# Eighteen of the 22 down k-tiles of each feed-forward stage by Strassen's seven products, on one core of a Trainium2

## The chip, the cores and the metric

One Trainium2 chip, of which the kernel uses one core. The metric is device time in microseconds of one execution. Five engines work beside each other: TensorE (PE; its weight loads are PEld), VectorE (DVE), ScalarE (ACT), GpSimd (POOL) and SyncE (SP), which here issues all transfers. The program gives each engine a list of its own instructions, and an instruction in it can name semaphores whose values it waits for.

## The reference

Two transformer blocks of two layers each, 512 tokens of width 1024, all in float32. Twelve stages follow each other; each one ends in a matrix product that is added to the running x. The four that matter here are the feed-forward stages, the third, sixth, ninth and twelfth:

```python
def conv_ffn(x, w_up, conv_k, conv_b, w_down):
    S = x.shape[1]
    h = x @ w_up
    r = CONV_W // 2
    hp = jnp.pad(h, ((0, 0), (r, r), (0, 0)))
    h = sum(hp[:, j:j + S] * conv_k[j] for j in range(CONV_W)) + conv_b
    a, b = jnp.split(h, 2, axis=-1)
    return (jax.nn.gelu(a, approximate=False) * b) @ w_down
...
def swiglu(xn, w_gate, w_up, w_down):
    return (jax.nn.silu(xn @ w_gate) * (xn @ w_up)) @ w_down
```

The hidden width is 2816, which is 22 tiles of 128. The first block has `conv_ffn` (a three-tap convolution over the tokens, GELU), the second `swiglu`. Both multiply 512 x 1024 by 1024 x 5632 (the up products) and 512 x 2816 by 2816 x 1024 (the down product).

## The kernel before

Every float32 product is made of three products of rounded parts: an operand a is kept as a high part ah (ScalarE copies it in the type fp32r) and a low part al (VectorE: a minus ah), and TensorE adds ah·bh, ah·bl and al·bh in PSUM. So each product of a 128x128 tile with a 128x512 tile is three matmuls.

`Script.build` writes one list of items (`mm`, `split`, `ev`, ...), and each engine's program is made by walking that list and taking what is its own. The order of the list is thus the order of every engine's queue.

Weights come in units of at most 1024 columns (two k-tiles of 512). `sync_program` loads a unit into one of three raw buffers (`wr`, 512 KB); `split` makes its high part on ScalarE (`wh`) and its low part on VectorE (`wl`, event `w_lo`) in one of NR = 5 slots. `prefetch` puts the split of unit j into the list when unit j-4 is taken up, and ScalarE waits there until TensorE has done with unit j-5, whose slot it takes (event `used`).

PSUM is used as eight banks. `take` hands out the bank that has been free longest, `give` returns it, and the first matmul into a bank waits for whatever last read it (`begin`).

A feed-forward stage (`ffn`) makes its hidden width two tiles at a time. An up product (`ups`) multiplies four column tiles (two of either half) by all tokens: four units of 24 matmuls, four banks. Behind it, in the first block, ScalarE and VectorE apply the taps (L1592, L2033, L2036), GELU and the product of the halves (L2043); the result is split into `ah` and `al`, which hold 12 tiles of the hidden width. After six up products `residual` runs the down product of the first ten tiles, after five more that of the other twelve, each for two halves of 512 output columns and four tiles of 128 tokens, in four banks; each bank's sum is added to x by VectorE (L1992, L1995).

## Time and profile before

| | us |
|---|---|
| three runs | 3466.55 to 3467.74, median 3467.57 |
| span of the profiled execution, first to last instruction | 3464.9 |
| TensorE busy in it | 3404.4 |
| VectorE busy in it | 1870.3 |
| ScalarE busy in it | 1401.5 |

A time of its own for the profiled execution isn't listed; its span lies 2.7 us below the median of the runs. The busy times say which engine is full; the chain that ended last says what the end waited for; the timeline shows single instructions with the idle time before them and what ended it.

### The profile page before, as it was taken

Reading aid. Unit: us, or ns where it says so; the run is one execution under the profiler, and the core shown is the slowest. Engines: PE = TensorE matmul, PEld = TensorE weight load, DVE = VectorE, ACT = ScalarE, POOL = GpSimd, SP = SyncE. Lnnn points to the kernel's source line nnn. Section 1 sums busy time; section 2 is a strip of 40 time slices with the busy share of each in tenths; the row PEclk is TensorE's granted clock in tenths of the full one; section 3 lists DMA queues with packets and bytes.
Section 4 is the critical chain, followed back from the end, with each engine's and each line's share of the span. In section 5 each row is a group of like instructions: output and inputs, shape, how many; then the busy total and the mean of one; then the engine's idle time right before and its main releaser. Section 6 shows DMA issues by size and latency. Waiting matters only on the chain.

```text
span 3464.9 us, 41693 instructions
## 1 busy us (share of the span) xinstructions
PE 3404.4 (98%) x16871; PEld 2849.4 (82%) x16871; DVE 1870.3 (54%) x3030; ACT 1401.5 (40%) x2489; POOL 252.1 (7%) x319
## 2 busy tenths in 40 slices
PE   9999999999999999999999999999999999999999
PEld 8888888888888888888888777888888887888887
DVE  5644566646565545676455695553333696543332
ACT  4543233424235333334243554544232565543231
POOL 1300210000032002000001020100000000100000
PEclk9999999999999999999999999999999999999999
DMA  4111342322331123423232222412222302313222
GB/s 160 56 55 62 109 158 73 104 97 92 98 105 60 49 86 114 141 68 103 98 98 77 75 71 90 132 57 96 98 97 98 104 28 90 105 55 108 95 96 79
DMA packets 89330, 315.13 MB, mean 91 GB/s; under 512 B 10673, under 2 KB 11441, under 8 KB 88625
## 3 DMA queue, kind: packets, MB, share of 16 engines
q1 hardware_dynamic: 89136, 312.46, 27.4%
q8 instruction: 133, 2.18, 0.3%
q14 instruction: 61, 0.49, 0.0%
HBM read 308.23 MB, written 4.19 MB: 90 GB/s over the span
## 4 chain that ended last, share of the span: by engine, by line
PE 88%; DVE 7%; ACT 2%; POOL 2%; issue 1%; DMA 0%; SPq 0%; DVEq 0%; ACTq 0%; POOLq 0%
PE bk L1182 76%; PE bk L1276 3%; PE bk L1240 2%; PE bk L1250 1%; PE bk L1196 1%; DVE ar L2165 1%; DVE wl L1792 1%; DVE st L2163 1%; PE bk L1367 1%; PE bk L1365 1%; PE bk L1366 1%; POOL x L2354 1%; POOL st L2286 1%; DVE x L1821 0%; DMA wr<-in_wpk 0%
## 5 line engine op out<-in xcount | busy, mean ns | idle before, releaser
L1182 PE MATMUL bk<-xh,wh 128*128 128x512 f32 (+1 forms) x2216 | 837.8, 378 | 5.1 <-DVE xl L1805 5.1
L1182 PE MATMUL bk<-xh,wl 128*128 128x512 f32 (+1 forms) x2216 | 830.3, 375 | 0.0
L1182 PE MATMUL bk<-xl,wh 128*128 128x512 f32 (+1 forms) x2216 | 829.6, 374 | 0.0
L1792 DVE TENSOR_TENSOR wl<-wr,wh 128x1024 fp32r<-128x1024 f32 (+1 forms) x372 | 449.4, 1218 | 660.7 <-ACT wh L1438 659.7
L1438 ACT ACTIVATE wh<-wr 128x1024 fp32r<-128x1024 f32 (+1 forms) x372 | 385.8, 1046 | 706.4 <-PE bk L1182 653.6
L1182 PEld LDWEIGHTS bk<-xh,wh 128*128 128x128 f32 x2216 | 417.5, 188 | 78.6 <-DVE wl L1798 3.8
L1182 PEld LDWEIGHTS bk<-xh,wl 128*128 128x128 f32 x2216 | 417.2, 188 | 75.3
L1182 PEld LDWEIGHTS bk<-xl,wh 128*128 128x128 f32 x2216 | 417.6, 188 | 72.0
L1182 PE MATMUL bk<-wh,ah 128*128 128x512 f32 x1184 | 466.6, 394 | 4.5 <-DVE al L2250 2.9
L1182 PE MATMUL bk<-wh,al 128*128 128x512 f32 x1184 | 461.7, 390 | 0.0
L1182 PE MATMUL bk<-wl,ah 128*128 128x512 f32 x1184 | 461.3, 390 | 0.0
L1798 DVE SCALAR_TENSOR_TENSOR wl<-wr,par,wh 128x512 fp32r<-128x512 f32 (+1 forms) x360 | 249.4, 738 | 308.2 <-ACT wh L1444 306.9
L1444 ACT ACTIVATE wh<-wr,par 128x512 fp32r<-128x512 f32 (+1 forms) x360 | 236.1, 708 | 335.8 <-PE bk L1182 328.8
L1182 PE MATMUL bk<-wh,xh 128*128 128x512 f32 (+1 forms) x768 | 295.6, 385 | 6.3 <-DVE wl L1792 6.3
L1182 PE MATMUL bk<-wh,xl 128*128 128x512 f32 (+1 forms) x768 | 289.4, 377 | 0.0
L1182 PE MATMUL bk<-wl,xh 128*128 128x512 f32 (+1 forms) x768 | 289.2, 377 | 0.0
L1182 PEld LDWEIGHTS bk<-wh,ah 128*128 128x128 f32 x1184 | 222.5, 188 | 51.9 <-issue 3.6
L1182 PEld LDWEIGHTS bk<-wh,al 128*128 128x128 f32 x1184 | 222.4, 188 | 46.5
L1182 PEld LDWEIGHTS bk<-wl,ah 128*128 128x128 f32 x1184 | 222.6, 188 | 45.5 <-issue 0.7
L2286 POOL TENSOR_SCALAR st<-st 128x1 f32<-128x1 f32 (+3 forms) x97 | 48.6, 502 | 2434.6 <-DVE st L1814 988.3
L1276 PE MATMUL bk<-ar 128*128 128x64 f32 (+2 forms) x1168 | 176.1, 286 | 11.9 <-ACT ar L1531 7.6
L1182 PEld LDWEIGHTS bk<-wh,xh 128*128 128x128 f32 x768 | 146.9, 191 | 34.1 <-DVE wl L1792 6.7
(276 smaller groups left out, 4095.5 us busy)
## 6 DMA issues: line engine op xcount, KB each, us to landing
wr<-in_wpk SPq DMA_DIRECT2D x540, 512.0 KB, 3.4
gb<-in_ln_g SPq DMA_DIRECT2D x6, 512.0 KB, 4.5
gb<-in_ln_b SPq DMA_DIRECT2D x6, 512.0 KB, 6.0
ar<-in_xT SPq DMA_DIRECT2D x8, 256.0 KB, 6.5
wr<-in_wpk SPq DMA_DIRECT2D x8, 256.0 KB, 6.0
ar<-in_memT SPq DMA_DIRECT2D x2, 1024.0 KB, 5.0
x<-in_x SPq DMA_DIRECT2D x4, 512.0 KB, 5.3
park<-x SPq DMA_DIRECT2D x4, 512.0 KB, 6.2
```

The lines of the kernel that those rows point to most:

```text
L1182: i = pe.e.matmul(dst, lw, rw, start=g not in opened, stop=end)
L1196: i = pe.e.transpose(ps[:, tile(q)], src[:, tile(j + q)], ident)
L1240: ins = pe.e.matmul(ps[:, 0:w], lw, rw, start=q == 0, stop=q == len(pairs) - 1)
L1250: ins = pe.e.transpose(ps[:, tile(q)], src[:, tile(q)], ident)
L1276: ins = pe.e.matmul(ps[:, col:col + A.dv], src[:, tile(q)], val, start=q == 0, stop=k == k1 - 1)
L1365: pe.e.matmul(ps[:, :], dh, oh[:, j:j + 512], start=j == 0, stop=False)
L1366: pe.e.matmul(ps[:, :], dh, ol[:, j:j + 512], start=False, stop=False)
L1438: act.e.activation(m.wh[:, s, 0:nk * cols], m.wr[:, r, 0:nk * cols], ACT.Copy) \
L1444: act.e.activation(m.wh[:, s, a], m.wr[:, r, a], ACT.Copy, scale=m.p(gain[0], gain[1] + kk, 1)) \
L1792: dve.e.tensor_tensor(m.wl[:, s, a], m.wr[:, r, a], m.wh[:, s, a].bitcast(F32), ALU.subtract) \
L1798: i = dve.e.scalar_tensor_tensor(m.wl[:, s, a], m.wr[:, r, a], m.p(gain[0], gain[1] + kk, 1), m.wh[:, s, a].bitcast(F32), ALU.mult, ALU.su ...
L2286: pool.e.tensor_scalar(out, var, scale, eps, ALU.mult, ALU.add).then_inc(*ev.up("pool_ev"))
```

## The change

Two neighbouring hidden tiles make a pair: 512 tokens x 256. A pair's part of the down product is cut into 2 x 2 blocks on either side: two halves of the tokens by two k-tiles on the left, two k-tiles by two halves of the output on the right. Instead of eight products of such blocks, seven are made (Winograd's form of Strassen's scheme), of sums and differences of the blocks. Nine of the eleven pairs are treated so, in three phases of three pairs; the last two pairs (k-tiles 18 to 21) go the old way in `last_pairs`.

- On the left, `comb` makes four sums of 256 columns a pair on VectorE, and a pair's split has 1792 columns in place of 1024 (`hid_hi`, `hid_lo`).
- On the right, the raw blocks of three pairs are loaded as three transfers of 1024 KB (`down_load`) into `wd`. `combo` makes four differences of 512 columns a pair there, in place, on VectorE, and each of the seven right sides is split: two units a product, of two pairs (1024 columns) and one pair (512 columns).
- `smm` multiplies a unit by the two tiles of 128 tokens of a half: 12 or 6 matmuls. A product's sum over the phase's three pairs lies in two banks, its home: products 1, 6 and 7 add up in home a, 5 and 3 in b, 2 has c and 4 has d.
- `sev` adds a home's two banks to the part or the two parts of x that need that sum; the next product of the same home waits for it (`AFTER`). Homes c, b, a and d are given back after products 2, 3, 7 and 4.
- A phase's seven products stand inside the up product of the next pair: seven units after its second unit, seven after its third. Since the up product has four banks and homes a and c two each, home b takes the banks that home c gives back.

```diff
+LEFT = {1: 0, 5: 4, 2: 2, 6: 5, 3: 6, 7: 1, 4: 3}
+RIGHT = {1: 0, 5: 1, 2: 2, 6: 1, 3: 3, 7: 0, 4: 2}
+COMBO = {5: "T1", 6: "T2", 7: "T3", 4: "T4"}
+ORDER = (1, 2, 5, 6, 3, 7, 4)
+HOME = {1: "a", 6: "a", 7: "a", 5: "b", 3: "b", 2: "c", 4: "d"}
+PART = {1: ((0, 0),), 5: ((1, 1),), 2: ((0, 0),), 6: ((0, 1),), 3: ((0, 1),), 7: ((1, 1), (1, 0)), 4: ((1, 0),)}
+AFTER = {6: 1, 7: 6, 3: 5}
...
+class Seven:
...
+    def __init__(self, si, ph, pairs):
+        self.si, self.ph, self.pairs = si, ph, tuple(pairs)
+        self.chunks = [self.pairs[:2]] + ([self.pairs[2:]] if len(pairs) > 2 else [])
+        self.slot, self.home = {}, {}
...
-        n = len(self.units) if self.total is None else self.total
-        while self.split < min(i + 1 + LOOK, self.rel + NR, n):
+        units = self.plan or self.units
+        while self.split < min(i + 1 + LOOK, self.rel + NR, len(units)):
+            if units[self.split][0] == "seven":
+                _, F, q, c = units[self.split]
+                for pair in F.chunks[c] if q in COMBO else ():
+                    self.add("combo", F, COMBO[q], pair)
             self.add("split", self.split)
             self.split += 1
...
+    def seven(self, F):
+
+
+        n = len(F.chunks)
+        for q in ORDER:
+            if HOME[q] not in F.home:
+                F.home[HOME[q]] = [self.take(), self.take()]
+            for c in range(n):
+                F.slot[q, c] = self.use(("seven", F, q, c))
+                self.add("smm", F, q, c)
+                self.rel += 1
+                self.prefetch(F.slot[q, c])
+                if c < n - 1:
+                    yield
+            for tt in range(2):
+                self.add("sev", F, q, tt)
+                if q in (2, 3, 7, 4):
+                    self.give(F.home[HOME[q]][tt])
+            yield
...
+
+
+        halves = [Gemm(si, "res", (hf, False, True), 4, ((name, (l, 18), hf * 512, hf * 512 + 512),), "hid", "T", 4,
+                       base=18) for hf in range(2)]
...
-        for m in range(0, 12, 2):
-            drive((ups(m), 1))
-        drive((self.residual(si, down, [l, 0], 10, "hid", norm=False), 1))
-        for m in range(12, 22, 2):
-            drive((ups(m), 1))
-        drive((self.residual(si, down, [l, 10], 12, "hid", first=False, base=10), 1))
+        def made(pair, seven=None, per=(0, 0, 0, 0), after=0, loads=None):
+            for step, _ in enumerate(ups(2 * pair)):
+                if loads is not None and step in (1, 2, 3):
+                    self.add("down_load", *loads, 3 * loads[0].ph + step - 1, l)
+                if seven is None:
+                    if self.soon:
+                        self.add(*self.soon.pop(0))
+                elif step < 2 and pair % 3 == 0 and self.soon:
+                    self.add(*self.soon.pop(0))
+                for _ in range(per[step] if seven else 0):
+                    next(seven, None)
+            if pair < 9:
+                self.add("comb", si, pair)
+            self.soon += [("hid_hi", si, pair), ("hid_lo", si, pair)]
+
+        F = [Seven(si, ph, range(3 * ph, 3 * ph + 3)) for ph in range(3)]
+        made(0)
+        made(1, loads=(F[0], None))
+        made(2)
+        for ph in range(3):
+            products = self.seven(F[ph])
+            pair = 3 * ph + 3
+            made(pair, products, (0, 7, 7, 0))
+            if ph < 2:
+                made(pair + 1)
+                drive((products, 1))
+                made(pair + 2, loads=(F[ph + 1], F[ph]))
...
+        while self.soon:
+            self.add(*self.soon.pop(0))
+        drive((self.last_pairs(si, down, l), 1))
...
+        self.wd = u(4096, 6144).rearrange("p (q b c) -> p q b c", q=3, b=4)
+        self.zx = [u(10368 + 768 * q, 768) for q in range(2)]
+        self.hh, self.hl = (a[:, :, :].rearrange("p k s -> p (k s)") for a in (self.ah, self.al))
...
+    def smm(F, q, c):
+        j = F.slot[q, c]
+        pe.wait_ge(*ev["w_lo", j])
+        for tt in range(2):
+            g = F.home[HOME[q]][tt]
+            ps = bk[sc.bank[g]]
+            if g not in opened:
+                begin(g)
+            if q in AFTER:
+                pe.wait_ge(*ev["sev", F.si, F.ph, AFTER[q], tt])
+            for kk, pair in enumerate(F.chunks[c]):
+                pe.wait_ge(*ev["hid", F.si, pair])
+                a = slice(tt * 128, tt * 128 + 128)
+                hh, hl = (m.hid(side, pair, LEFT[q], 256)[:, a] for side in (m.hh, m.hl))
+                wh, wl = (side[:, j % NR, kk * 512:kk * 512 + 512] for side in (m.wh, m.wl))
+                whole = c == len(F.chunks) - 1 and kk == len(F.chunks[c]) - 1
+                for n, (lw, rw) in enumerate(((hh, wh), (hh, wl), (hl, wh))):
+                    i = pe.e.matmul(ps[:, :], lw, rw, start=g not in opened, stop=whole and n == 2, skip_group_check=True)
+                    opened.add(g)
+            names = [("grp7", F.si, F.ph, q, tt)] if whole else []
+            if tt:
+                names.append(("used", j))
+            if names:
+                i.then_inc(*ev.up("mm", *names))
...
+    def split_seven(j):
+        _, F, q, c = sc.units[j]
+        act.wait_ge(*ev["used", j - NR])
+        for pair in F.chunks[c]:
+            act.wait_ge(*ev[(COMBO[q], F.si, pair) if q in COMBO else ("d_sw", F.si, pair)])
+        n = F.at(c)[1]
+        act.e.activation(m.wh[:, j % NR, 0:n * 512].rearrange("p (k c) -> p k c", k=n), m.right(F, q, c), ACT.Copy) \
+            .then_inc(*ev.up("w_hi", ("w_hi", j, 0)))
...
+    def hid_hi(si, pair):
+        if pair >= 3:
+            act.wait_ge(*ev["grp7", si, pair // 3 - 1, 4, 1])
...
+        act.wait_ge(*ev["comb", si, pair])
+        act.e.activation(m.hid(m.hh, pair, 0, 1024), m.z(si, pair), ACT.Copy)
+        act.e.activation(m.hid(m.hh, pair, 4, 768), m.zx[pair % 2], ACT.Copy) \
+            .then_inc(*ev.up("x_hi", ("hid_hi", si, pair)))
...
+    def split_seven(j):
+        _, F, q, c = sc.units[j]
+        n = F.at(c)[1]
+        part = lambda a: a[:, j % NR, 0:n * 512].rearrange("p (k c) -> p k c", k=n)
+        dve.wait_ge(*ev["w_hi", j, 0])
+        dve.e.tensor_tensor(part(m.wl), m.right(F, q, c), part(m.wh).bitcast(F32), ALU.subtract) \
+            .then_inc(*ev.up("w_lo", ("w_lo", j)))
+
+    def comb(si, pair):
+        z, zx = heads(m.z(si, pair), 4), heads(m.zx[pair % 2], 3)
+        for p in range(2):
+            dve.wait_ge(*ev["prod", si, 2 * pair + p])
+        if pair >= 2:
+            dve.wait_ge(*ev["hid", si, pair - 2])
+        dve.e.tensor_tensor(zx[:, 0, :], z[:, 1, :], z[:, 3, :], ALU.add).then_inc(*ev.up("dve_ev"))
+        own()
+        dve.e.tensor_tensor(zx[:, 1, :], zx[:, 0, :], z[:, 0, :], ALU.subtract).then_inc(*ev.up("dve_ev"))
+        dve.e.tensor_tensor(z[:, 1, :], z[:, 0, :], z[:, 1, :], ALU.subtract).then_inc(*ev.up("dve_ev"))
+        own()
+        dve.e.tensor_tensor(zx[:, 2, :], z[:, 2, :], zx[:, 1, :], ALU.subtract) \
+            .then_inc(*ev.up("dve_ev", ("comb", si, pair)))
...
+    def hid_lo(si, pair):
+        dve.wait_ge(*ev["hid_hi", si, pair])
+        i = dve.e.tensor_tensor(m.hid(m.hl, pair, 0, 1024), m.z(si, pair), m.hid(m.hh, pair, 0, 1024).bitcast(F32),
+                                ALU.subtract)
+        if pair >= 9:
+            i.then_inc(*ev.up("x_lo", ("hid", si, pair)))
+            return
+        dve.e.tensor_tensor(m.hid(m.hl, pair, 4, 768), m.zx[pair % 2], m.hid(m.hh, pair, 4, 768).bitcast(F32),
+                            ALU.subtract).then_inc(*ev.up("x_lo", ("hid", si, pair)))
...
+    def combo(F, name, pair):
+        w = m.wd[:, F.pairs.index(pair)]
+        dst, x, y = {"T1": (1, 1, 0), "T2": (1, 3, 1), "T3": (0, 1, 0), "T4": (2, 2, 1)}[name]
+        if name == "T1":
+            dve.wait_ge(*ev["d_sw", F.si, pair])
+        else:
+            dve.wait_ge(*ev["w_lo", F.slot_of({"T2": 5, "T3": 1, "T4": 2}[name], pair)])
+            dve.wait_ge(*ev["T1" if name == "T2" else "T2", F.si, pair])
+        dve.e.tensor_tensor(w[:, dst, :], w[:, x, :], w[:, y, :], ALU.subtract) \
+            .then_inc(*ev.up("dve_ev", (name, F.si, pair)))
...
+    def sev(F, q, tt):
+        ps = bk[sc.bank[F.home[HOME[q]][tt]]]
+        dve.wait_ge(*ev["grp7", F.si, F.ph, q, tt])
+        names = [("sev", F.si, F.ph, q, tt)]
+        if q in (2, 3, 7, 4):
+            names.append(("free", F.home[HOME[q]][tt]))
+        for n, (half, hf) in enumerate(PART[q]):
+            t = 2 * half + tt
+            xs = m.x[:, t, hf * 512:hf * 512 + 512]
+            marks = names if n == len(PART[q]) - 1 else []
+            own()
+            if F.si < 6 and F.ph == 0 and (q in (1, 5, 6) or (q, hf) == (7, 0)):
+                i = dve.e.scalar_tensor_tensor(xs, xs, ALPHA, ps[:, :], ALU.mult, ALU.add)
+            else:
+                i = dve.e.tensor_tensor(xs, xs, ps[:, :], ALU.add)
+            i.then_inc(*ev.up("dve_ev", *marks))
...
+    def down_load(F, before, pair, l):
+        n = F.pairs.index(pair)
+        if before is None:
+            sp.wait_ge(*ev["act", F.si, 0])
+        else:
+            sp.wait_ge(*ev["w_lo", before.slot_of(4, before.pairs[n])])
+        sp.e.dma_start(m.wd[:, n].rearrange("p b c -> p (b c)"), ins["wdn"][(F.si // 6 * 2 + l) * 9 + pair, :, :]) \
+            .then_inc(*ev.up(f"d_sw{n}", ("d_sw", F.si, pair), by=16))
 
```

**VectorE, first phase of the first feed-forward stage.** Before, the down product of this stage stands on VectorE as weight splits (L1792) and additions to x (L1992), four of these after each half:

```order
L1792 TENSOR_TENSOR wl<-wr,wh 128x1024 [waits w_hi] x5
L1992 SCALAR_TENSOR_TENSOR x<-x,bk 128x512 [waits dve_ev,mm] x4
L1792 TENSOR_TENSOR wl<-wr,wh 128x1024 [waits w_hi] x5
L1992 SCALAR_TENSOR_TENSOR x<-x,bk 128x512 [waits dve_ev,mm] x4
L1792 TENSOR_TENSOR wl<-wr,wh 128x1024 [waits w_hi] x4
```

Now, from the first difference of the phase on: L2028 is `combo`, L1993 the split of a right side, L2043 and L2045 are `sev` (for product 1 and product 2), L2057 is the split of the up product's third unit. The unit split in the first L1993 row is product 5's first:

```order
L2028 TENSOR_TENSOR ar<-ar 128x512 [waits d_sw0]
L2028 TENSOR_TENSOR ar<-ar 128x512 [waits d_sw1]
L1993 TENSOR_TENSOR wl<-ar,wh 128x1024 [waits w_hi]
L2028 TENSOR_TENSOR ar<-ar 128x512 [waits d_sw2]
L1993 TENSOR_TENSOR wl<-ar,wh 128x512 [waits w_hi]
L2043 SCALAR_TENSOR_TENSOR x<-x,bk 128x512 [waits dve_ev,mm] x2
L2028 TENSOR_TENSOR ar<-ar 128x512 [waits w_lo]
L2028 TENSOR_TENSOR ar<-ar 128x512
L1993 TENSOR_TENSOR wl<-ar,wh 128x1024 [waits w_hi]
L2057 TENSOR_TENSOR wl<-wr,wh 128x1024 [waits w_hi]
L2045 TENSOR_TENSOR x<-x,bk 128x512 [waits dve_ev,mm] x2
```

Between the last splits and the additions that end a product there now stand the differences and splits of units that come later in TensorE's order, and the third unit of the up product; the additions for product 2 are the last of these rows.

**TensorE, the same phase.** Before, a step of the down product goes through the four banks in turn, two k-tiles each (numbers are banks), and waits for a bank at its first use:

```order
L1182 MATMUL bk5<-wh,ah 128x512 [waits x_lo]
L1182 MATMUL bk5<-wl,ah 128x512
L1182 MATMUL bk5<-wh,al 128x512
L1182 MATMUL bk4<-wh,ah 128x512 [waits dve_ev]
L1182 MATMUL bk4<-wl,ah 128x512
L1182 MATMUL bk4<-wh,al 128x512
L1182 MATMUL bk4<-wh,ah 128x512
```

Now, the end of product 2 (home c, banks 0 and 1) and the beginning of product 5 (home b, the same banks):

```order
L1369 MATMUL bk1<-wh,ah 128x512
L1369 MATMUL bk1<-wl,ah 128x512
L1369 MATMUL bk1<-wh,al 128x512
L1369 MATMUL bk0<-wh,ah 128x512 [waits dve_ev,w_lo]
L1369 MATMUL bk0<-wl,ah 128x512
L1369 MATMUL bk0<-wh,al 128x512
L1369 MATMUL bk0<-wh,ah 128x512
L1369 MATMUL bk0<-wl,ah 128x512
L1369 MATMUL bk0<-wh,al 128x512
L1369 MATMUL bk1<-wh,ah 128x512 [waits dve_ev]
```

The first matmul of product 5 waits on VectorE (`dve_ev`) for bank 0, which product 2 has filled six matmuls before, and the seventh for bank 1.

**ScalarE, before the second phase's products.** Before, behind an up product: the hidden tiles' high parts (L1602), four weight copies (L1438), the next up product's taps (L1592) and GELU (L1597):

```order
L1602 ACTIVATE ah<-ar 128x512 [waits dve_ev] x2
L1438 ACTIVATE wh<-wr 128x1024 [waits d_w0]
L1438 ACTIVATE wh<-wr 128x1024 [waits mm,d_w1]
L1438 ACTIVATE wh<-wr 128x1024 [waits mm,d_w2]
L1438 ACTIVATE wh<-wr 128x1024 [waits mm,d_w0]
L1592 ACTIVATE ar<-bk,par 128x512 [waits x_lo,mm] x2
L1597 ACTIVATE ar<-ar 128x512 [waits dve_ev]
```

Now, at the pair before the second phase: a weight copy (L1650), the hidden pair's high parts (L1636, L1637), a second weight copy, the copies for product 1's two units (L1623), the taps of the pair (L1805) and GELU (L1810):

```order
L1650 ACTIVATE wh<-wr 128x1024 [waits d_w0]
L1636 ACTIVATE ah<-ar 128x1024 [waits dve_ev]
L1637 ACTIVATE ah<-ar 128x768
L1650 ACTIVATE wh<-wr 128x1024 [waits mm,d_w1]
L1623 ACTIVATE wh<-ar 128x1024 [waits d_sw1,d_sw0,mm]
L1623 ACTIVATE wh<-ar 128x512 [waits d_sw2,mm]
L1805 ACTIVATE ar<-bk,par 128x512 [waits x_lo,mm]
L1805 ACTIVATE ar<-bk,par 128x512 [waits mm]
L1810 ACTIVATE ar<-ar 128x512 [waits dve_ev]
```

The two copies for product 1 wait for the phase's three loads (d_sw0 to d_sw2) and stand ahead of the taps. On SyncE these three loads stand together behind the up weights' load that waits for the second weight copy's low part.

## Rows read from the trace of the kernel before

**Rows 1.** The page's head and two engines of its first part.

```profile
span 3464.9 us, 41693 instructions
PE 3404.4 (98%) x16871; PEld 2849.4 (82%) x16871; DVE 1870.3 (54%) x3030; ACT 1401.5 (40%) x2489; POOL 252.1 (7%) x319
```

**Rows 2.** Chain in order of time, first and last of four feed-forward stages.

```profile
591.37 348.00 PE bk L1182 x1590
...
3109.95 351.71 PE bk L1182 x1608
```

**Rows 3.** Window inside the first feed-forward stage; columns as named.

```profile
core 0: us, PE busy (x) PEld busy (x) DVE busy (x) ACT busy (x) POOL busy (x), PEclk, DMA share, GB/s
627.70:932.00 304.30, 304.30 (x1344) 252.11 (x1344) 158.80 (x191) 108.22 (x132) 0.00 (x0) 1.00 0.30 97
```

**Rows 4.** Timeline of TensorE: start, length, instruction, an up product and a down unit.

```profile
605.97 0.40 PE L1182 MATMUL bk<-xh,wh 128*128 128x512 f32 x1
742.00 0.39 PE L1182 MATMUL bk<-wh,ah 128*128 128x512 f32 x1
747.44 0.39 PE L1182 MATMUL bk<-wh,ah 128*128 128x512 f32 x1
```

**Rows 5.** Groups by line and shape, VectorE and ScalarE: mean ns after the bar.

```profile
L1792 DVE TENSOR_TENSOR wl<-wr,wh 128x1024 fp32r<-128x1024 f32 x364 | 444.0, 1229 | 654.2 <-ACT wh L1438 653.2
L2043 DVE TENSOR_TENSOR ar<-ar 128x512 f32<-128x512 f32 x44 | 28.5, 688 | 0.8
L1992 DVE SCALAR_TENSOR_TENSOR x<-x,bk 128x512 f32<-128x512 f32 x48 | 32.9, 686 | 10.0 <-PE bk L1182 7.3
L1798 DVE SCALAR_TENSOR_TENSOR wl<-wr,par,wh 128x512 fp32r<-128x512 f32 x352 | 247.7, 748 | 308.2 <-ACT wh L1444 306.9
L1921 DVE COPY ar<-bk 128x256 f32<-128x256 f32 x50 | 20.8, 417 | 6.2 <-PE bk L1250 5.9
L1438 ACT ACTIVATE wh<-wr 128x1024 fp32r<-128x1024 f32 x364 | 380.8, 1055 | 699.2 <-PE bk L1182 653.6 <-DMA wr<-in_wpk 45.5
L1602 ACT ACTIVATE ah<-ar 128x512 fp32r<-128x512 f32 x44 | 27.2, 633 | 51.8 <-DVE ar L2043 51.8
```

**Rows 6.** Timeline of VectorE behind one up product of the first stage.

```profile
624.81 0.74 DVE L2033 SCALAR_TENSOR_TENSOR ar<-bk,par,ar 128x511 f32<-128x511 f32 x1
...
630.72 1.29 DVE L2043 TENSOR_TENSOR ar<-ar 128x512 f32<-128x512 f32 x2
632.12 1.29 DVE L2048 TENSOR_TENSOR al<-ar,ah 128x512 fp32r<-128x512 f32 x2
```

**Rows 7.** Timeline of all engines: one weight unit handed on.

```profile
742.26 1.06 ACT L1438 ACTIVATE wh<-wr 128x1024 fp32r<-128x1024 f32 x1 [4.38 <-PE bk L1182]
...
743.35 1.23 DVE L1792 TENSOR_TENSOR wl<-wr,wh 128x1024 fp32r<-128x1024 f32 x1 [0.47 <-ACT wh L1438]
...
744.60 0.33 SPq L2395 DMA_DIRECT2D wr<-in_wpk  x1
```

**Rows 8.** The page's part on transfers: size, median us to landing.

```profile
wr<-in_wpk SPq DMA_DIRECT2D x540, 512.0 KB, 3.4
ar<-in_memT SPq DMA_DIRECT2D x2, 1024.0 KB, 5.0
```

**Rows 9.** Timeline of TensorE where it resumes after idling; idle in brackets.

```profile
5.67 0.79 PE L1182 MATMUL bk<-wh,xh 128*128 128x512 f32 x1 [5.67 <-DVE wl L1792]
...
10.95 0.63 PE L1182 MATMUL bk<-wh,xh 128*128 128x512 f32 x1
...
2031.17 0.63 PE L1333 MATMUL bk<-cst,ar 128*128 128x128 f32 x4 [2.49 <-DVE ar L2108]
...
2886.24 0.47 PE L1182 MATMUL bk<-wh,ah 128*128 128x512 f32 x1 [2.48 <-DVE al L2250]
```

**Rows 10.** Windows of TensorE behind two pauses: length, busy, clock, DMA share, GB/s.

```profile
2031.20:2037.20 6.00, 6.00 (x22) 0.72 0.11 44
2886.20:2892.20 6.00, 5.55 (x23) 1.00 0.34 98
```

More of the change, by code:

```diff
@@ L193, in __init__ @@
         self.last_gate, self.last_branch, self.conv_g = {}, {}, None
+        self.soon = []
         self.build()
+        self.raws = [j for j, d in enumerate(self.units) if d[0] != "seven"]
+        self.raw = {j: r for r, j in enumerate(self.raws)}
     def add(self, *item):
@@ new lines, in last_pairs, with part, finish @@
+    def last_pairs(self, si, name, l):
+        halves = [Gemm(si, "res", (hf, False, True), 4, ((name, (l, 18), hf * 512, hf * 512 + 512),), "hid", "T", 4,
+                       base=18) for hf in range(2)]
+        self.last_res = halves[1]
+        def part(t, u):
+            for G in halves:
+                if u == 0:
+                    G.grp.append(self.take())
+                    if t == 0:
+                        G.unit[0] = self.use((0, 2, G.pieces, None))
+                elif t == 0:
+                    G.unit[1] = self.use((2, 2, G.pieces, None))
+                self.add("mm", G, u, [t], None, t == NT - 1)
+                if t == NT - 1:
+                    self.rel += 1
+                    self.prefetch(G.unit[u])
+        def finish(t):
+            if si == 11:
+                for hf, G in enumerate(halves):
+                    self.add("ev", G, t)
+                    self.give(G.grp[t])
+                    self.add("store", hf, t)
+                return
+            self.add("ev", halves[0], t)
+            self.give(halves[0].grp[t])
+            if t < 2:
+                self.close(si, t)
+            elif t == 2:
+                self.turn_x(si, 0)
+                self.leave(2)
+        for t in range(2):
+            part(t, 0)
+        yield
+        for t in range(2):
+            part(t, 1)
+            finish(t)
+            yield
+        for t in range(2, NT):
+            for u in range(2):
+                part(t, u)
+            finish(t)
+            yield
+        if si != 11:
+            late = [("ln", si, 2), ("turn", si, 2), ("norm", si, 3)] if si in (2, 5) else \
+                [("ln", si, 2), ("norm", si, 3), ("turn", si, 2)]
+            self.rest = [("turn", si, 1)] + late + [("turn", si, 3)]
@@ L605, in ups @@
             return self.gemm(G, self.ev(G), head=m == 0)
[L606 to L611 removed]
+        def made(pair, seven=None, per=(0, 0, 0, 0), after=0, loads=None):
[3 more added lines that the diff above has]
+                if seven is None:
+                    if self.soon:
+                        self.add(*self.soon.pop(0))
[19 more added lines that the diff above has]
+            else:
+                held, self.soon = self.soon, []
+                steps = ups(2 * pair + 2)
+                for step in range(4):
+                    next(steps)
+                    if step < 2:
+                        for _ in range(3):
+                            next(products, None)
+                    if step == 1:
+                        drive((products, 1))
+                        self.soon = held
+                    elif self.soon:
+                        self.add(*self.soon.pop(0))
+                drive((steps, 1))
+                self.soon += [("hid_hi", si, 10), ("hid_lo", si, 10)]
+        while self.soon:
+            self.add(*self.soon.pop(0))
+        drive((self.last_pairs(si, down, l), 1))
     def mixer2(self):
@@ L1455, in rms @@
         else:
-            act.wait_ge(*ev["res", si, 1, t])
+            for hf in range(2):
+                act.wait_ge(*ev["res", si, hf, t])
         if t >= 2 and si > 5:
@@ L2407, in split @@
     def split(j):
-        if j + NRAW < len(sc.units):
+        if j in sc.raw and sc.raw[j] + NRAW < len(sc.raws):
             sp.wait_ge(*ev["w_lo", j])
-            weights(j + NRAW)
+            weights(sc.raw[j] + NRAW)
     def row(name, l, n):
```

98 lines of the change are left out of this document (54 added, 44 removed).

## The prediction

> **What bounds the kernel now.** I read the page's head first, then the chain of work that ended last in order of time, then windows and the timeline inside the feed-forward stages. TensorE is busy for 98% of the span and VectorE for 54% [rows 1]. In each of the four feed-forward stages the chain is one unbroken piece of matmuls on TensorE, 348 to 352 us long [rows 2]: nothing is waited for there, so the stage costs what its matmuls cost. A down unit of 24 matmuls takes 5.44 us from its first to the next one's first [rows 4], 0.2267 us a matmul; an up product of 96 takes 21.76 us. VectorE is busy for 159 of 304 us there and ScalarE for 108, at full clock [rows 3]. A matmul less is therefore 0.2267 us less, as long as nothing new makes TensorE wait.
>
> **What is removed.** 18 k-tiles by 2 output halves by 4 token tiles by 3 are 432 matmuls a stage; 9 pairs by 7 products by 2 token tiles by 3 are 378. That is 54 less a stage, 18 less in each of 12 phases (4.08 us a phase), 216 in all: **-49.0 us**. The last four k-tiles stay as they were.
>
> **What VectorE gets.** Per phase, with the rows for one operation [rows 5]: seven splits of 1024 and seven of 512 columns (1.23 and 0.69) are 13.4 us, twelve differences of 512 (as L2043, 0.69) 8.3, sixteen additions to x (0.69) 11.0: 32.7 us beside products that take TensorE 126 matmuls, 28.6 us. So during the products VectorE has more to do than TensorE. Over a stage it still fits; what decides is who waits inside a phase, and there the order of VectorE's queue counts. Between a difference and the split made of it also stands a copy on ScalarE, and VectorE stands still meanwhile, since the split is next in its queue. A hand-over is short: the copy starts 0.26 us after the next unit's first matmul, VectorE 0.03 us after the copy's end, the next load 0.02 us after VectorE's [rows 4, 7].
>
> **The wait at product 5.** Product 5's banks are those of product 2, so its first matmul waits until VectorE has added product 2's first bank to x. TensorE comes there 36 matmuls (8.16 us) after the start of product 1, which I call T. When is VectorE there? I follow its queue in the first phase of a `conv_ffn` stage. The taps begin 2.9 us before their up product ends (605.97 + 21.76 = 627.73 against 624.81 [rows 4, 6]); two more units (10.88 us) follow up to T, so they begin at T-13.8, and the products of the halves are done 7.2 us later, at T-6.6 [rows 6]. Then, with 0.03 us a hand-over and 0.1 us off where two of a kind follow each other:
>
> The four sums of 256 columns (0.417 each at most [rows 5]) end at T-5.0. Product 2's first split ends at -3.8. Its second split waits for a copy that stands behind the hidden pair's copies on ScalarE (1792 columns, 1.9 us, then 0.6): it ends at -1.8. The hidden pair's low parts (1792 columns, 2.05 us) end at +0.25. Two differences: 1.5. Copy and split of product 5's first unit: 2.6, 3.8. Difference, copy, split for its second: 4.4, 5.1, 5.75. Two additions for product 1: 7.2. Two differences, copy, split for product 6: 8.45, 9.55, 10.75. The split of the up product's third unit: 11.9. The first addition for product 2: **T+12.6**. TensorE waits from 8.16, **4.5 us**, more than the 4.08 us that the phase saves. Rows for 256 and 768 columns from an arena to itself aren't in the trace; between nothing saved and 0.1 us each, and with the pairs' overlap between 0 and 0.1 us, the chain ends between T+11.5 and T+13.5.
>
> After that TensorE sets the pace again. Product 4 takes the banks of home b and waits for product 3's additions; by the same walk these are there 0.3 us before TensorE, and the up product's fourth unit and the next up product's banks come in time too.
>
> In a `swiglu` stage the pair's work behind the up product is two multiplications, so VectorE is early, and the copy for product 5's first unit has to wait until TensorE has left the unit five before it (T+0.26). From there: splits at 2.5 and 4.45, two additions 5.9, differences 7.15, product 6's split 9.4, two scaled splits for the up unit (0.75 each [rows 5]) 10.85, first addition 11.55: a wait of **3.4 us**, in all three phases.
>
> **The loads of the second and third phase** of a `conv_ffn` stage. They stand on SyncE behind the load that waits for the second unit's low part of the up product; VectorE makes that behind the taps of the pair before, 10.2 us after the up product's start. Then come 512 KB and three times 1024 KB. 512 KB land in 3.4 us and 1024 KB in 5.0 [rows 8], so each further 512 KB costs 1.6: the second 1024 KB are there at about 20 us, the third at about 23. ScalarE's copies for product 1 wait for them, and the pair's first tap stands behind these: it starts at about 23 in place of 18 us, **5 us late** (bounds 0, if transfers overlap better, and 8). All of VectorE's queue up to the addition for product 2 moves by that: TensorE waits 2.6 us for the hidden pair and 6.9 at product 5, 9.5 us in the phase. In the first phase the loads come a whole up product earlier, and in `swiglu` the late copies meet slack (0.9 us late, hidden by the T+0.26 above).
>
> **After the last up product** `last_pairs` needs the eleventh pair after 24 matmuls (5.44 us); taps, products, copy and split give it 6.7 us after the up product's end in `conv_ffn`: 1.3 us. In the tail VectorE has one more addition a tile, hidden behind 24 matmuls a tile in place of 18.
>
> **The clock.** Behind a pause of 2.49 us the granted clock went to half (1.2 GHz): in the 6 us after it the mean was 0.72, 1.7 us lost. Behind one of 2.48 us it stayed at 1.00 [rows 9, 10]. At the program's start, after 5.67 us of waiting, the first twelve matmuls took 5.28 us, 2.6 more than at 0.2267 [rows 4, 9]. So a pause of these lengths costs between 0 and 2.6 us more. I take 1.5 after 3.4 us, 2.0 after 4.5, 2.6 after 6.9. The Trainium skill ("TensorE: Matmul & The Clock Gate", section "What's actually happening") says that the array's clock is low by default and that activity keeps it up. By that rule none of the 12 pauses would go unpunished; the two rows of equal length show that it isn't so sharp here.
>
> **Sum.** `conv_ffn`, a stage: waits 4.5 + 9.5 + 9.5 + 1.3 = 24.8, clock 2.0 + 2.6 + 2.6 = 7.2. `swiglu`: waits 10.2, clock 4.5. Twice both: 93.4 us lost, 49.0 gained: **+44 us**. Made against the span, 3464.9 + 44 = 3509; the median lies 2.7 above the span, so **3512 us**.
>
> **Rivals.**
> - *Faster, about 3421:* VectorE reaches product 2's addition before TensorE needs it, and the matmuls saved are all gained. For it: VectorE has 145 us to spare in the stage. Against it: it would have to come 4.4 us (3.4 in `swiglu`) earlier, which is a third of the queue from T-5 on; half of that would bring about 3470. It decides at one point, the first matmul of product 5.
> - *Loads in time, about 3490:* the 5 us of the later phases vanish in four phases (20 us, and about 2 of clock). It speaks for it that TensorE's work gives SyncE 10 us; against it the 3.5 MB in a row.
> - *The clock stays up, about 3489:* the 2.48 us row speaks for it, the other two against it.
> - *Both of these, about 3467*: no change that can be measured (I take 0.2%, 7 us, for that).
> - *More waits, about 3550:* the 0.3 us in front of product 4 don't hold. Each further us a phase is 12 us, and a second fall of the clock comes with it.
> - *The change doesn't do what it says:* TensorE's list is 216 rows shorter, so this falls away.
>
> **How the numbers follow.** The forecast as summed: 0.45 (3500 to 3530). Loads in time or clock up, one of them: 0.27. More waits: 0.10. No change: 0.06. Faster: 0.12. The range goes from 3462, where the faster case begins, to 3552. Slower by over 0.2%: 0.45 + 0.27 + 0.10 = 0.82.
>
> **What would show it.** In the profile after: TensorE idle 12 times, each time ended by VectorE's addition (L2043 or L2045), 4 to 5 us in the first phase of a `conv_ffn` stage, 7 in the later ones after a shorter wait for the hidden pair's low parts (L2017), 3 to 4 in `swiglu`; a granted clock of 0.5 for some us behind them; ScalarE waiting for the load of `wd` at L1623. If there are no waits at those additions, or they are under 2 us, the prediction is wrong at its core; if only the wait for the loads is missing, by 22 us.

## The result, and the profile after

The changed kernel takes 3535.65 us (median of four runs, 3534.43 to 3536.64), 1.0198 times the kernel before (95% interval 1.0184 to 1.0213). The forecast was 3512, inside a range of 3462 to 3552. The span of the profiled execution grew by 67.7 us, from 3464.9 [rows 1]:

```profile
span 3532.6 us, 42102 instructions
...
PE 3391.4 (96%) x16655; PEld 2827.4 (80%) x16655; DVE 2204.3 (62%) x3566; ACT 1476.4 (42%) x2577; POOL 252.6 (7%) x319
```

TensorE has 216 matmuls less, and the list of its waits by line and releaser has three rows of over 1 us that the kernel before had not, and one that has grown (the second last; 6.4 us in 7 waits before; us in total, times, longest):

```profile
PE bk L1369 <- DVE x L2045: 55.8, 12, 6.7
PE bk L1344 <- DVE al L2012: 14.8, 4, 5.4
PE bk L1344 <- DVE xl L2070: 9.0, 9, 1.6
...
PE bk L1369 <- DVE al L2017: 4.6, 4, 1.3
```

Twelve waits for an addition to x (`sev`), one a phase; four for a hidden pair's low part inside the phases, and four for one in front of the last pairs; `xl` is the low part of a tile of x in front of a stage. TensorE's timeline where it resumes, in the first `conv_ffn` stage and, from 2480 on, in the first `swiglu` stage:

```profile
672.26 0.47 PE L1369 MATMUL bk<-wh,ah 128*128 128x512 f32 x1 [4.39 <-DVE x L2045]
763.94 0.47 PE L1369 MATMUL bk<-wh,ah 128*128 128x512 f32 x1 [1.31 <-DVE al L2017]
776.39 0.77 PE L1369 MATMUL bk<-wh,ah 128*128 128x512 f32 x1 [6.74 <-DVE x L2045]
869.04 0.47 PE L1369 MATMUL bk<-wh,ah 128*128 128x512 f32 x1 [1.11 <-DVE al L2017]
881.49 0.77 PE L1369 MATMUL bk<-wh,ah 128*128 128x512 f32 x1 [6.75 <-DVE x L2045]
941.82 0.77 PE L1344 MATMUL bk<-wh,ah 128*128 128x512 f32 x1 [5.38 <-DVE al L2012]
...
2480.44 0.47 PE L1369 MATMUL bk<-wh,ah 128*128 128x512 f32 x1 [3.34 <-DVE x L2045]
2577.91 0.76 PE L1369 MATMUL bk<-wh,ah 128*128 128x512 f32 x1 [3.35 <-DVE x L2045]
2676.93 0.76 PE L1369 MATMUL bk<-wh,ah 128*128 128x512 f32 x1 [3.34 <-DVE x L2045]
2733.85 0.47 PE L1344 MATMUL bk<-wh,ah 128*128 128x512 f32 x1 [2.01 <-DVE al L2012]
```

A matmul takes 0.39 us at full clock; those rows that show 0.77 began at half. Windows of 6 us behind some of these pauses:

```profile
core 0: us, PE busy (x) PEld busy (x) DVE busy (x) ACT busy (x) POOL busy (x), PEclk, DMA share, GB/s
672.30:678.30 6.00, 6.00 (x19) 4.74 (x20) 2.23 (x4) 1.72 (x3) 0.00 (x0) 0.72 0.29 91
776.40:782.40 6.00, 6.00 (x14) 4.75 (x15) 1.93 (x3) 1.15 (x2) 0.00 (x0) 0.50 0.27 87
881.50:887.50 6.00, 6.00 (x20) 4.81 (x21) 2.26 (x4) 1.74 (x3) 0.00 (x0) 0.72 0.28 87
941.90:947.90 6.00, 6.00 (x18) 4.73 (x19) 2.19 (x2) 0.74 (x1) 0.00 (x0) 0.64 0.28 87
...
2577.95:2583.95 6.00, 6.00 (x20) 4.84 (x21) 2.28 (x4) 1.80 (x3) 0.00 (x0) 0.73 0.27 90
2480.50:2486.50 6.00, 6.00 (x27) 4.96 (x28) 3.72 (x6) 2.33 (x3) 0.00 (x0) 1.00 0.32 90
```

What the clock took in such a window is 6 us times one minus the mean clock: 1.7, 3.0, 1.7 and 2.2 us in this stage, 8.5 together, and nothing behind the pause that ended at 2480.44, where 27 matmuls stand in place of 20. The same windows in the other stages give 8.2, 4.9 and 6.7, in all 28.3 us.

Two of the predicted mechanisms can be read directly. VectorE's queue in front of the first wait (the additions for product 2 are the last row; their first ends at 672.11, and TensorE goes on 0.15 us later):

```profile
666.66 1.29 DVE L2028 TENSOR_TENSOR ar<-ar 128x512 f32<-128x512 f32 x2
669.15 1.22 DVE L1993 TENSOR_TENSOR wl<-ar,wh 128x1024 fp32r<-128x1024 f32 x1 [1.20 <-ACT wh L1623]
670.30 1.22 DVE L2057 TENSOR_TENSOR wl<-wr,wh 128x1024 fp32r<-128x1024 f32 x1
671.43 1.47 DVE L2045 TENSOR_TENSOR x<-x,bk 128x512 f32<-128x512 f32 x2
```

And the loads of `wd` in front of the second phase: SyncE issues the three at 737.58, ScalarE's two copies wait for them, and the pair's first tap stands behind the second copy (SyncE's, ScalarE's and VectorE's timelines):

```profile
737.58 1.38 SPq L2661 DMA_DIRECT2D ar<-in_wdn  x3
...
745.97 1.06 ACT L1623 ACTIVATE wh<-ar 128x1024 fp32r<-128x1024 f32 x1 [10.05 <-DMA ar<-in_wdn]
748.40 0.63 ACT L1623 ACTIVATE wh<-ar 128x512 fp32r<-128x512 f32 x1 [1.37 <-DMA ar<-in_wdn]
748.94 1.43 ACT L1805 ACTIVATE ar<-bk,par 128x512 f32<-128x512 f32 x2
...
749.74 0.75 DVE L2298 SCALAR_TENSOR_TENSOR ar<-bk,par,ar 128x511 f32<-128x511 f32 x1
```

### The profile page after: what moved, and what is told of

Same layout as the page of the kernel before. It is cut to its first block and busy times, and to the rows that moved or that the text cites. A ratio compares the mean times of both kernels' runs of the same rounds, so it can differ in the third digit from the quotient of the medians.

```text
span 3532.6 us, 42102 instructions
## 1 busy us (share of the span) xinstructions
PE 3391.4 (96%) x16655; PEld 2827.4 (80%) x16655; DVE 2204.3 (62%) x3566; ACT 1476.4 (42%) x2577; POOL 252.6 (7%) x319
## 5 line engine op out<-in xcount | busy, mean ns | idle before, releaser
L2057 DVE TENSOR_TENSOR wl<-wr,wh 128x1024 fp32r<-128x1024 f32 (+1 forms) x300 | 361.0, 1212 | 320.0 <-ACT wh L1650 318.9
L1650 ACT ACTIVATE wh<-wr 128x1024 fp32r<-128x1024 f32 (+1 forms) x300 | 309.9, 1043 | 341.9 <-PE bk L1344 259.1
L1623 ACT ACTIVATE wh<-ar 128x1024 fp32r<-128x1024 f32 (+1 forms) x168 | 142.0, 845 | 473.2 <-DVE ar L2028 197.6
L1993 DVE TENSOR_TENSOR wl<-ar,wh 128x1024 fp32r<-128x1024 f32 (+1 forms) x168 | 161.0, 958 | 258.8 <-ACT wh L1623 258.6
L1344 PE MATMUL bk<-wh,ah 128*128 128x512 f32 x608 | 246.8, 406 | 19.0 <-DVE al L2012 14.8
L1369 PE MATMUL bk<-wh,ah 128*128 128x512 f32 x504 | 206.2, 409 | 60.4 <-DVE x L2045 55.8
L1344 PE MATMUL bk<-wh,al 128*128 128x512 f32 x608 | 241.4, 397 | 0.0
L1344 PE MATMUL bk<-wl,ah 128*128 128x512 f32 x608 | 241.0, 396 | 0.0
L1369 PE MATMUL bk<-wl,ah 128*128 128x512 f32 x504 | 204.1, 405 | 0.0
L1369 PE MATMUL bk<-wh,al 128*128 128x512 f32 x504 | 203.7, 404 | 0.0
```

The lines of the kernel that those rows point to most:

```text
L1344: i = pe.e.matmul(dst, lw, rw, start=g not in opened, stop=end)
L1369: i = pe.e.matmul(ps[:, :], lw, rw, start=g not in opened, stop=whole and n == 2, skip_group_check=True)
L1623: act.e.activation(m.wh[:, j % NR, 0:n * 512].rearrange("p (k c) -> p k c", k=n), m.right(F, q, c), ACT.Copy) \
L1650: act.e.activation(m.wh[:, s, 0:nk * cols], m.wr[:, r, 0:nk * cols], ACT.Copy) \
L1993: dve.e.tensor_tensor(part(m.wl), m.right(F, q, c), part(m.wh).bitcast(F32), ALU.subtract) \
L2057: dve.e.tensor_tensor(m.wl[:, s, a], m.wr[:, r, a], m.wh[:, s, a].bitcast(F32), ALU.subtract) \
```

## Experiments

Theory: TensorE waits at single places, and each wait comes from what stands ahead of one instruction in VectorE's or SyncE's queue, so each can be moved away by itself. Rival: VectorE has too much to do beside the products, and a wait taken away at one place comes back at the next. The medians below stand beside 3535.65; each ratio is to the kernel before, run beside that kernel.

**1. The additions for product 2 early.** A mark is taken before product 2's first unit, and its two additions are put into the list there:

```diff
+            early = len(self.items) if q == 2 else early
...
-                self.add("sev", F, q, tt)
+                self.items.insert(early + tt if q == 2 else len(self.items), ("sev", F, q, tt))
```

> The additions for product 2 stand in VectorE's queue directly behind those for product 1, ahead of product 6's two differences and split and of the up product's third unit; nothing else changes. Theory (the order of VectorE's queue makes the wait at product 5): the wait goes to 0 to 0.5 us in the first phase of a conv_ffn stage and in swiglu, and from 6.7 to about 2.1 us in the later phases of conv_ffn, where the late loads stay. Waits fall from 75 to about 30 us, and the clock gives back some 15 to 20: about 3472 us (3462 to 3485). Rival (VectorE has too much to do beside the products): the same time is waited for a little later, at product 6, 3 or 4, and the kernel stays at 3520 to 3536 us.

Measured: 3511.43 us, ratio to the kernel before 1.0124 (1.0109 to 1.0139). Of the 64 us that I expected, 24 came. The wait at product 5 is down to 0.19 us in the first phase of `conv_ffn` and in `swiglu`, but product 4, which takes home b's banks from product 3, now waits (TensorE's timeline, then VectorE's around product 2's additions):

```profile
694.27 0.47 PE L1369 MATMUL bk<-wh,ah 128*128 128x512 f32 x1 [2.42 <-DVE x L2045]
...
666.74 1.48 DVE L2043 SCALAR_TENSOR_TENSOR x<-x,bk 128x512 f32<-128x512 f32 x2
668.71 1.48 DVE L2045 TENSOR_TENSOR x<-x,bk 128x512 f32<-128x512 f32 x2 [0.49 <-PE bk L1369]
670.10 1.28 DVE L2028 TENSOR_TENSOR ar<-ar 128x512 f32<-128x512 f32 x2
672.60 1.22 DVE L1993 TENSOR_TENSOR wl<-ar,wh 128x1024 fp32r<-128x1024 f32 x1 [1.21 <-ACT wh L1623]
```

VectorE is now early at product 2 (it waits 0.49 us for TensorE). The additions to x behind products still cost 34.6 us, now in 24 waits.

**2. Other matmuls between product 2 and product 5.**

```diff
-            made(pair, products, (0, 7, 7, 0))
+            made(pair, products, (0, 4, 10, 0))
```

> Four units of products behind the up product's second unit and ten behind its third, in place of seven and seven: the up product's third unit (24 matmuls, 5.44 us) stands between product 2 and product 5. VectorE's work is the same. Theory (the wait is for one addition at a fixed place): at product 5 nothing is waited for in the first conv_ffn phase and in swiglu, 1.3 us in the later conv_ffn phases; the waits for the hidden pairs stay. Waits fall from 75 to about 23 us, clock gives back about 20: about 3464 us (3455 to 3480). Rival (VectorE has too much to do beside the products): the wait comes back between product 6 and product 4, where ten units now stand in a row, and the time stays over 3510.

Measured: 3517.10 us, 1.0143 (1.0127 to 1.0158). Of the 72 us expected, 19 came. The same: under 0.3 us at product 5 in the first phase of `conv_ffn` and in `swiglu`, 1.3 in the later phases of `conv_ffn`, and 2.7 to 3.0 at product 4 in every phase:

```profile
693.76 0.77 PE L1369 MATMUL bk<-wh,ah 128*128 128x512 f32 x1 [2.71 <-DVE x L2045]
```

The second run lies where the rival was put (over 3510), the first between theory (up to 3485) and rival (from 3520); in both, with one wait gone, VectorE is late at the next place. But is it late by its work? In the first run VectorE was busy for 26.6 of the 36.05 us from 661.05 to 697.10. Part of the rest is pauses behind differences, as the 1.21 above: the copy on ScalarE has to come between.

**3. Each difference a unit earlier.** `prefetch` puts the differences of the next right side ahead of the split of this one, so that VectorE works while ScalarE copies:

```diff
-            if units[self.split][0] == "seven":
-                _, F, q, c = units[self.split]
+            for _, F, q, c in [u for u in units[self.split:self.split + 3] if u[0] == "seven"][:2]:
                 for pair in F.chunks[c] if q in COMBO else ():
-                    self.add("combo", F, COMBO[q], pair)
+                    if ("combo", F, COMBO[q], pair) not in self.items[-200:]:
+                        self.add("combo", F, COMBO[q], pair)
```

> Each difference stands one weight unit earlier in VectorE's queue, ahead of the split of the unit before, so that VectorE has it to do while ScalarE copies that unit; the additions stay where they were. Theory (behind each difference VectorE stands still for the copy made of it, 1.2 and 0.8 us a product): the additions for product 2 come 1.7 us earlier, those for product 3 some 5 us: waits of 2.7 us in the first conv_ffn phase, 5.0 in the later ones, 1.7 in swiglu, nothing at product 4; 20 us of waits and some 5 of clock: about 3510 us (3500 to 3518). Rival (VectorE is short by its own work): 3525 to 3536.

Measured: 3488.34 us, 1.0058 (1.0042 to 1.0075): 47 us less with the same work, nearly twice what I expected. VectorE's timeline in the first phase:

```profile
662.90 1.29 DVE L2028 TENSOR_TENSOR ar<-ar 128x512 f32<-128x512 f32 x2
664.12 0.68 DVE L1993 TENSOR_TENSOR wl<-ar,wh 128x512 fp32r<-128x512 f32 x1
664.72 1.48 DVE L2043 SCALAR_TENSOR_TENSOR x<-x,bk 128x512 f32<-128x512 f32 x2
666.11 0.68 DVE L2028 TENSOR_TENSOR ar<-ar 128x512 f32<-128x512 f32 x1
666.71 1.22 DVE L1993 TENSOR_TENSOR wl<-ar,wh 128x1024 fp32r<-128x1024 f32 x1
```

The splits stand behind differences without a pause; nothing is waited for at product 4, and 1.80 us at product 5 (1.65 to 1.66 in `swiglu`, 2.8 in the later `conv_ffn` phases).

**4. Both.**

> Both edits: the additions for product 2 directly behind those for product 1, and each difference one unit earlier. Theory (two things make the wait: what stands ahead of the additions, and the pauses for the copies): no wait at product 5 in the first conv_ffn phase and in swiglu, 2 us in the later conv_ffn phases from the late loads, and none at product 4, where 2.4 us were waited for with the additions alone moved. About 28 us of waits in place of 75: 3470 us (3460 to 3482). Rival (VectorE's own work is too long): the wait at product 4 stays and the kernel takes about 3505.

Measured: 3459.16 us, 0.9979 (0.997 to 0.9989), 11 us under the 3470 expected: the 2 us a phase that the late loads were to leave at product 5 did not come. For an addition to x TensorE waits only 0.19 us a phase, at product 5. That much the order of the banks leaves: between product 2's last matmul into bank 0 and product 5's first stand three matmuls (0.68 us), not six as the part on TensorE's list has it, and the addition that falls between takes 0.69. With the pauses filled, VectorE's 32.7 us a phase do fit; so the rival in its plain form falls, and the theory too, as far as it held the order of one addition for the whole cause.

**5. The loads one pair earlier**, alone:

```diff
-                made(pair + 1)
+                made(pair + 1, loads=(F[ph + 1], F[ph]))
                 drive((products, 1))
-                made(pair + 2, loads=(F[ph + 1], F[ph]))
+                made(pair + 2)
```

> The three loads of wd for the second and third phase are issued inside the up product one pair earlier. Theory (these loads come 5 us late in conv_ffn): in the four later conv_ffn phases the wait for the hidden pair (1.1 to 1.3 us) goes and the wait at product 5 falls from 6.7 to the first phase's 4.4; 14 us of waits and 2 to 5 us of clock: about 3518 us (3514 to 3523). Rival (the lateness comes from VectorE's and ScalarE's own queues): no change, 3535.

Measured: 3520.13 us, 1.0152 (1.0137 to 1.0167). The later phases of `conv_ffn` now wait as the first does, and no longer for the hidden pair; `swiglu` is as before:

```profile
772.28 0.77 PE L1369 MATMUL bk<-wh,ah 128*128 128x512 f32 x1 [4.37 <-DVE x L2045]
```

**6. The tenth pair's parts ahead of the eleventh pair's**, alone. They are put into the list behind the second unit of the last up product:

```diff
-                        self.soon = held
+                        self.items += held
```

> The tenth hidden pair's copy and low part stand behind the second unit of the last up product, ahead of the taps (or products) of the eleventh pair. Theory (TensorE waits before the last pairs' matmuls because the tenth pair's low part stands behind the eleventh pair's work on VectorE): the wait of 5.4 us in conv_ffn becomes 1.1 us, now for the eleventh pair, and that of 2.0 us in swiglu goes. 12.6 us of waits and 4 to 8 us of clock: about 3516 us (3512 to 3523). Rival (VectorE is simply late there): under 3 us.

Measured: 3517.17 us, 1.0141 (1.0124 to 1.0157). 1.21 us is left in `conv_ffn` in front of the eleventh pair's matmuls (5.38 before this edit), and nothing in `swiglu`:

```profile
943.86 0.47 PE L1344 MATMUL bk<-wh,ah 128*128 128x512 f32 x1 [1.21 <-DVE al L2012]
```

**7. Everything together**, once with the first edit and once with the second in its place:

> The four edits together: additions for product 2 early, differences a unit ahead, the loads of wd one pair earlier, the tenth pair's parts ahead of the eleventh pair's. If the waits are what the single edits showed, some 2 to 5 us of waits are left in the four stages, the 49 us of matmuls are gained, and the 10 to 12 us that were lost behind the stages stay lost: about 3433 us (3425 to 3445), faster than the kernel before. Rival: new waits of 2 us a phase turn up, 3455 to 3465.

> As the four edits together, but in place of moving the additions for product 2, the up product's third unit stands between product 2 and product 5 (blocks of four and ten units). If 5.44 us of other matmuls do for product 5 what an earlier addition does, about the same as with the additions moved, 3435 us (3427 to 3450). Rival: ten units in a row outrun VectorE and wait 1 to 3 us at product 4, 3450 to 3470.

Measured: 3434.76 us, 0.9907 (0.9892 to 0.9921), and 3428.07 us, 0.9887 (0.9872 to 0.9901). Both beat the kernel before, the second by 39 us of the 49 that the matmuls are worth. In its stages 1.2 us is left in front of each of the `conv_ffn` stages' eleventh pairs, and the clock stays up in all four; the kernel with the first edit keeps the twelve waits of 0.19 us. The page of the second:

```profile
span 3424.4 us, 42102 instructions
...
PE 3354.5 (98%) x16655; PEld 2804.0 (82%) x16655; DVE 2201.0 (64%) x3566; ACT 1484.8 (43%) x2577; POOL 252.3 (7%) x319
```

VectorE is busy for 2201 us, as in the changed kernel (2204): 108 us came from order alone.

**8. The differences on GpSimd**: `combo` moves from VectorE's program to GpSimd's, with `dve` become `pool`, and nothing else.

> The changed kernel with its differences on GpSimd in place of VectorE, nothing else moved. A GpSimd row of the same shape takes 1.36 to 1.39 us where VectorE takes 0.69. Theory (pauses and order in VectorE's queue): GpSimd makes the differences ahead of time, VectorE loses 8.3 us of work and its pauses behind them a phase, and the additions for product 2 come at about T+8.4: waits under 0.5 us at product 5 in the first conv_ffn phase and in swiglu, none at product 4, the late loads and the tenth pair as before (11 us a conv_ffn stage, 2 a swiglu stage): about 3462 us (3455 to 3475). Rival (the slower GpSimd is itself waited for, as its differences stand between VectorE's split and ScalarE's copy): 3485 to 3530.

Measured: 3539.77 us, 1.0209 (1.0192 to 1.0226); a miss. The waits at product 5 are 3.8 to 4.9 us in all phases. GpSimd's nine differences of a stretch, and VectorE's rows meanwhile (L2046 and L2034 are this kernel's lines for the up unit's split and `sev`):

```profile
662.76 14.09 POOL L2553 TENSOR_TENSOR ar<-ar 128x512 f32<-128x512 f32 x9 [28.85 <-DVE wl L1993]
...
666.96 2.38 DVE L1993 TENSOR_TENSOR wl<-ar,wh 128x1024 fp32r<-128x1024 f32 x1 [0.97 <-ACT wh L1623]
669.26 2.28 DVE L2046 TENSOR_TENSOR wl<-wr,wh 128x1024 fp32r<-128x1024 f32 x1
671.46 1.47 DVE L2034 TENSOR_TENSOR x<-x,bk 128x512 f32<-128x512 f32 x2
```

The two splits take 2.38 and 2.28 us in place of 1.22, the additions, which read PSUM, 1.47 a pair as ever. Product 6's two differences take 3.1 us (from 662.76 to ScalarE's copy at 665.86) in place of 1.29. So GpSimd's time stands on the same chain, where VectorE stands still for 0.97 us behind it, and VectorE's splits grow beside it by 1.2 + 1.1 us. From the end of product 5's first split to the end of the first addition for product 2 VectorE now takes 9.5 us (662.68 to 672.14) in place of 8.8 (663.30 to 672.11), with three differences less in its queue. The two shares weren't tried apart.

**9. The tail by output halves**, on the best kernel: in `last_pairs`, all four token tiles of the first half, then the second half tile by tile.

> The best kernel so far (3428 us) with the last four k-tiles made by output halves: all four token tiles of the first half, then the second half tile by tile, so that behind the last matmul VectorE has one addition and one row of statistics a tile less. Theory (what is lost behind the conv_ffn stages, 3.8 and 4.1 us from the last pairs to the next stage, is VectorE's two additions a tile): 4 to 8 us less, 3422 (3419 to 3425). Rival (it is lost elsewhere): 3426 to 3430.

Measured: 3434.49 us, 0.9905 (0.9891 to 0.992): 6 us slower than the best, a miss. The first tile is now ready for the next stage later, and TensorE waits for its low part (3.74 us behind the second `conv_ffn` stage, 1.93 behind the first, where the best kernel had 1.01 and 1.21). Behind both waits the clock fell, 1.7 us in the 6 us that follow; behind the best kernel's it stayed up:

```profile
1871.71 0.77 PE L1344 MATMUL bk<-wh,xh 128*128 128x512 f32 x1 [3.74 <-DVE xl L2070]
```

## Why the prediction was right, and where its sizes were off

The direction, the main wait and its size were right by the mechanism that the prediction had. The total was not: 67.7 us more in place of 44. The time stayed inside the range because that was 90 us wide, and the outcome with the highest chance (3500 to 3530) was missed by 6 us. Two terms were too high by 6.4 us (the loads) and 2.8 (the clock at product 5) and hid a part of what was left out, and that is luck.

| term, us | predicted | measured |
|---|---|---|
| matmuls | -49.0 | -49.0 (216 less) |
| product 5, first phase of `conv_ffn`, two | 9.0 | 8.8 |
| later phases of `conv_ffn`, four, with the hidden pair | 38.0 | 31.6 |
| product 5, `swiglu`, six | 20.4 | 20.1 |
| in front of and inside the last pairs, four | 2.6 | 14.8 |
| clock in the four stages | 23.4 | 28.3 |
| everything else | 0 | 13.1 (what is left of 67.7) |

- *The wait at product 5* was right to a tenth: the walk through VectorE's queue gave T+12.6 for the first addition, and with T at 659.5 (the first matmul of product 1) its end is 672.11. `swiglu` had 3.35 for 3.4. Experiments 1 and 2 show the place. What the walk gave for product 4 ("0.3 us before TensorE") came out too: the addition ends at 695.48, TensorE's first matmul is at 695.77. It was a margin that held only because TensorE came there 4.4 us late. The rival "more waits" had put its waits there; they came in front of the last pairs.
- *The loads* were right in mechanism: issued at 737.6, the last copy starts at 748.4. At product 5 the wait was 6.7 (6.9), for the hidden pair 1.2 (2.6), 1.6 us a phase less than summed. The size that was off is the landing: the two copies start as their loads land, 745.97 and 748.40, so a further 1024 KB took 2.4 us, 1.2 per 512 KB in place of 1.6. Experiment 5 gives back 15.5 us where the rival "loads in time" had put 22.
- *The last pairs* were mis-sized. The prediction has 1.3 us there, for the eleventh pair, which is needed "after 24 matmuls". I overlooked the tenth: `hid_lo` of it was put into the list behind the last unit of the up product, so behind the eleventh pair's taps on VectorE (in `swiglu` behind its products). TensorE waits for the tenth before the first of those 24 matmuls, 5.4 and 2.0 us. Experiment 6 shows it; the 1.2 us that it leaves is the predicted 1.3.
- *The clock*: 1.5 to 2.6 us a pause was about right (1.6 to 3.0, and nothing once; 20.6 us for the twelve at product 5 in place of 23.4), but four more pauses of over 2 us stood in front of the last pairs, and the clock fell at all four (7.7 us). Of the twelve at product 5, it fell at eleven. The Trainium skill ("TensorE: Matmul & The Clock Gate", section "What's actually happening") says that the throttled clock is the default and that activity releases it. That no pause would go unpunished was the prediction's own reading of it, and the pause of 3.34 us before 2480.44 shows that it went too far.
- *Everything else* was put at nothing. From the turn in front of the first stage to the last turn behind it (a turn is TensorE's transposing of a tile of x, L1383) it took 400.8 us in place of 375.2, 25.6 more, of which -12.2 (matmuls) + 25.7 (waits) + 8.5 (clock) are explained; 3.6 are left, and 4.1, 1.5 and 1.7 in the other stages. The trace shows two parts. First, a pause costs more than its idle time, which is counted from the end of the last matmul: from start to start the first pause took 4.78 us, 4.39 of them idle, where 0.23 is usual, and the matmul behind it stands 0.08 us longer than usual ahead of the next. That is 0.24 us a pause and, as an estimate from this one, 1.4 for the six of the first stage and almost 5 for all twenty. Second, the tail of the first stage has two waits that the kernel before had not (in the second they are 0.80 and 1.00; TensorE's timeline, then ScalarE's):

```profile
968.73 0.50 PE L1344 MATMUL bk<-wh,xh 128*128 128x512 f32 x1 [0.51 <-DVE wl L2057]
975.04 0.50 PE L1344 MATMUL bk<-wh,xh 128*128 128x512 f32 x1 [1.05 <-DVE xl L2070]
...
962.84 1.06 ACT L1650 ACTIVATE wh<-wr 128x1024 fp32r<-128x1024 f32 x1 [0.78 <-PE bk L1344]
972.07 1.06 ACT L1650 ACTIVATE wh<-wr 128x1024 fp32r<-128x1024 f32 x1 [5.46 <-DMA wr<-in_wpk]
973.04 1.06 ACT L1661 ACTIVATE xh<-bk 128x512 fp32r<-128x512 f32 x2
```

VectorE splits the unit copied at 962.84 only at 967.46, 4.6 us later (1.4 in the kernel before), behind two additions and two rows of statistics a tile where it had one of each. So the buffer's next load comes later, ScalarE stands 5.46 us for it, and the tile's copy behind that. "One more addition a tile, hidden" thus did not hold. That the additions are the cause is read from one trace and not tested: experiment 9 moved them and ran into other waits. Outside of the four stages 2.2 us were added in all, where two falls of the clock more than before took 1.7 each.
- *The rival "faster"* was priced at 3421, from the point where VectorE comes before TensorE to product 5. That point alone brought 3511 (experiment 1): the pauses and the other waits had to go too, and then 3428 were measured. The 4.4 us are also a quarter of the 17.6 us of queue from T-5 on, not a third.

## What to carry to other kernels

When work moves from the full engine to a half-empty one, the second engine's share of busy time doesn't answer whether it fits: follow its queue, with its pauses for other engines, up to each instruction that the full engine waits for, and once a wait is removed, walk to the next one. Pauses in a chain between two engines (difference, copy, split) are filled by putting the next round's independent work ahead of the step that waits; here that was worth 47 us, and with the early addition 76, without an instruction less. Behind most waits of TensorE of over 2 us in the changed kernel the clock fell too, which cost another 1.6 to 3.0 us each.

## What the runs showed of the hardware that was not expected

GpSimd beside VectorE isn't free: VectorE's subtraction of two SBUF tiles grew from 1.22 to 2.28 and 2.38 us while GpSimd subtracted SBUF tiles too, and its additions from PSUM kept 0.68 us each. The Trainium skill ("SBUF — State Buffer", section "Who interferes with whom") says that a VectorE instruction with two SBUF inputs contends with a GpSimd instruction that reads SBUF, and one with at most one such input, outside of the modes that use two ports, doesn't; both halves agree with these rows.

Whether the clock falls at a pause of TensorE doesn't follow from the pause's length alone. In experiment 3 none of the eight pauses of 1.65 to 1.80 us was followed by a fall; in experiment 1 five of the six of 2.28 to 2.33 us in `swiglu` were, while in the changed kernel one of 3.34 us was not. The same pause, in front of product 5 in the first `swiglu` phase, was followed by a fall in experiment 6 (3.34 us, ended at 2468.83) and by none in experiment 5 (3.34 us, ended at 2465.55).
